# Expert loop of a hybrid decoder layer: both tasks of a pair scattered back together in the odd turns

## The chip, the core and the metric

The kernel runs on one core of one Trainium2 chip. Time is device time in microseconds (us) of one execution; the time before is the median of three runs, 1754.84 us. Engines are named as in the profile: PE (TensorE matrix products; PEld its weight loads), DVE (VectorE), ACT (ScalarE), POOL (GpSimd), SP (SyncE, which here only issues transfers; SPq is its queue).

## The reference, cut to what matters

The layer is a token mixer with a norm, then a mixture of experts with a norm. The change touches only the mixture:

```python
logits = (h @ router_w + router_b)
top_v, top_i = lax.top_k(logits, 4)                # 4 of 32 experts for each of 256 tokens
combine = sum(one_hot(top_i, 32) * softmax(top_v)) # weight of expert e for each token
for e in range(32):
    g = minimum(h @ w_gate[e] + b_gate[e], 7.0)
    u = clip(h @ w_up[e] + b_up[e], -7.0, 7.0)
    act = g * sigmoid(1.702 * g) * (u + 1.0)
    out = out + combine[:, e:e+1] * (act @ w_down[e] + b_down[e])
x = layer_norm(ALPHA * x + (1.0 + g2) * out, ln2_g, ln2_b)
```

D_MODEL is 2048, an expert's width 512, and everything is float32: 12 MiB of weights for each expert, 384 MiB in all.

## The kernel before, in words

The mixer and the router take the first 726 us. After them comes the expert loop. A **task** is one expert with at most 64 of its tokens (SLOTS); an expert with more tokens gets a further task behind the 32. In this run there are 33 tasks, numbered 0 to 32. Tokens are sorted to slots by products with 0/1 matrices: `gather` turns h into the 64 columns of a task (both tasks of a pair at once, in the odd turns), and `scatter` brings the 64 rows that the expert made back to the 256 tokens.

A **turn** X of PE is: gate and up products of task X in four pieces u = 0 to 3 (`gate_and_up`, L1073; each 16 recorded matmuls, on two 64-column halves of the array at once), and between them, for earlier tasks: the transposes of gate and up of X-1 (`turn_gate_up`), the transposed choice matrix of X-1 (`turn_choice`), the down products of X-1 in four parts c = 0 to 3 (`down`, L1120), the scatter of X-2 in four steps, one behind each piece (L1107), and in odd turns four pieces of the gather for the next pair (L1050). Even turns have no gather. Turns 2 to 29 are a loop over pairs (FULL = 14 rounds); turn 30 is written out, and turns 31 and 32 are a second loop, over single tasks, whose turns gather for one task each. The tail after turn 32 finishes tasks 31 and 32 and the last norm.

A scatter step takes one half of the tokens (128) and one half of the columns (1024). The 64 rows of a task lie twice on the partitions: partitions 0 to 63 hold some columns, 64 to 127 others. So a step is four products with 64 rows each, in pairs that use the two row halves of the array: `y_hi` with both halves, then `y_lo` with both halves (y is split in two fp32r numbers). DVE then adds each bank to the output with the token's weight (`add_back`, L2050, scalar `comb`).

Behind the down products of a task, at the start of the next turn, comes the **row chain**: DVE makes `y` from the down banks times 1 + g2 (L2074, two instructions of 512 columns), ACT rounds it to `y_hi` (L1196, two), DVE subtracts to `y_lo` (L2078, two). ACT works in written order, so its copy of the next gate and up result (`gu_sb`, L1196), for which `turn_gate_up` on PE waits (`gu_copied`), stands behind both `y_hi`.

SP issues the weights: 12 transfers of 1 MiB a task, each into its own slot of a ring of 12. A slot is refilled as soon as PE has used it (`gu_used`, `down_used`), always one task ahead for gate and up. All order is written by hand; engines meet by semaphores only.

## Time and profile before

| | us |
|---|---|
| median of 3 runs (1752.44 to 1755.14) | 1754.84 |
| the profiled execution, its own time | 1758.51 |
| its span, first to last instruction | 1756.8 |
| PE busy in it | 1644.9 |
| DVE busy | 959.3 |
| ACT busy | 503.4 |
| DMA queue q1, share of the 16 engines | 77.4% |

The profile is of one execution on the hardware. "Busy" is the time in which an engine worked on an instruction; for PE the ends are modelled, so a busy PE is not PE at its peak. Most of the span's second half is the expert loop. A wait is put down to the engine or transfer that ended last before it. The chain of waits follows the end of the program back to what released each step.

### The profile page before, as it was taken

How to read it: one execution, taken by the hardware profiler on the slowest of the kernel's cores; microseconds unless marked ns; L12 is line 12 of the kernel's file. 1: busy time of each engine (PE TensorE's matmuls, PEld its weight loads, DVE VectorE, ACT ScalarE, POOL GpSimd, SP SyncE). 2: the span in 40 equal slices, each digit the busy share in tenths (PEclk: the TensorE clock that was granted, in tenths of full speed). 3: DMA queues.
4: the chain of work that ended last, by engine and by line, in shares of the span. 5: the costliest groups of instructions: out<-in, count | busy, mean ns of one | idle time of the engine just before them, and what ended most of it. 6: DMA issues, size and time to landing. Idle time of an engine off the chain costs nothing.

```text
span 1756.8 us, 22540 instructions
## 1 busy us (share of the span) xinstructions
PE 1644.9 (94%) x8135; PEld 949.4 (54%) x8135; DVE 959.3 (55%) x1317; ACT 503.4 (29%) x862; POOL 75.1 (4%) x141
## 2 busy tenths in 40 slices
PE   2799999999999999799999999999999999999983
PEld 1667887888877887533444344434443344334441
DVE  6886788875777887444343433343334333433337
ACT  2333344543553433311221112112221221122121
POOL 3110000100001100000000000000000000000000
PEclk8798999999999999899999999999999999999996
DMA  9996899997758897889999999999999999999962
GB/s 385 388 408 192 313 376 344 333 333 241 282 186 316 319 354 268 318 305 389 426 427 427 427 428 427 427 427 427 427 428 427 427 427 427 427 427 427 426 259 124
DMA packets 136243, 638.84 MB, mean 364 GB/s; under 512 B 12178, under 2 KB 13650, under 8 KB 76514
## 3 DMA queue, kind: packets, MB, share of 16 engines
q1 hardware_dynamic: 119360, 545.88, 77.4%
q0 software_dynamic: 15088, 89.46, 13.5%
q10 hardware_dynamic: 1746, 2.82, 0.4%
q8 instruction: 33, 0.54, 0.1%
q14 instruction: 16, 0.13, 0.0%
HBM read 635.99 MB, written 2.14 MB: 363 GB/s over the span
## 4 chain that ended last, share of the span: by engine, by line
PE 84%; DMA 9%; DVE 4%; issue 1%; ACT 1%; ACTq 0%; SPq 0%; DVEq 0%
PE bank L1073 24%; PE bank L1120 12%; PE bank L726 11%; PE bank L727 10%; PE bank L728 10%; PE bank L1050 7%; DMA late<-in_w_up 6%; PE bank L1107 4%; PE bank L677 2%; DMA ada<-in_w_ada 1%; DMA raw<-in_w_in 1%; DVE acc L1554 1%; PE bank L1062 1%; DMA raw<-in_w_o 1%; PE bank L711 1%
## 5 line engine op out<-in xcount | busy, mean ns | idle before, releaser
L2050 DVE SCALAR_TENSOR_TENSOR out_acc<-bank,comb,out_acc 128x512 f32<-128x512 f32 x264 | 185.9, 746 | 428.7 <-PE bank L1107 428.6
L727 PE MATMUL bank<-raw_lo,hT_hi 128*128 128x512 f32 x704 | 280.3, 398 | 0.0
L1120 PE MATMUL bank<-late,act 128*64 128x512 f32 x1056 | 251.7, 608 | 2.8 <-DVE act L2067 2.8
L1453 ACT ACTIVATE tok_ab<-bank,shift_col,gain_col 128x128 f32<-128x128 f32 (+1 forms) x288 | 106.5, 450 | 349.1 <-PE bank L1050 310.5
L1073 PE MATMUL bank<-raw,tok_b 128*64 128x512 f32 x816 | 186.3, 598 | 0.2
L1073 PE MATMUL bank<-raw,tok_ab 128*64 128x512 f32 x768 | 173.8, 594 | 0.0
L1597 DVE TENSOR_TENSOR raw_lo<-raw,w_hi_a 128x1024 fp32r<-128x1024 f32 x104 | 125.6, 1222 | 80.6 <-ACT w_hi_a L1196 80.6
L1196 ACT ACTIVATE w_hi_a<-raw 128x1024 fp32r<-128x1024 f32 x104 | 109.8, 1060 | 205.8 <-PE bank L728 133.5
L1196 ACT ACTIVATE w_hi_b<-raw 128x1024 fp32r<-128x1024 f32 x104 | 109.3, 1061 | 156.3 <-PE bank L728 129.8
L726 PE MATMUL bank<-w_hi_a,hT_hi 128*128 128x512 f32 x352 | 142.9, 406 | 9.6 <-issue 4.4
L727 PEld LDWEIGHTS bank<-raw_lo,hT_hi 128*128 128x128 f32 x704 | 134.3, 191 | 30.0
L1050 PEld LDWEIGHTS bank<-sel,h 128*128 128x128 f32 x1024 | 121.2, 194 | 39.3 <-issue 25.9
L726 PE MATMUL bank<-w_hi_b,hT_hi 128*128 128x512 f32 x352 | 140.8, 400 | 1.4 <-DVE raw_lo L1597 1.3
L728 PE MATMUL bank<-w_hi_a,hT_lo 128*128 128x512 f32 x352 | 140.7, 400 | 0.0
L1597 DVE TENSOR_TENSOR raw_lo<-raw,w_hi_b 128x1024 fp32r<-128x1024 f32 x104 | 124.5, 1220 | 28.0 <-ACT w_hi_b L1196 27.3
L728 PE MATMUL bank<-w_hi_b,hT_lo 128*128 128x512 f32 x352 | 138.7, 394 | 0.0
L1120 PEld LDWEIGHTS bank<-late,act 128*64 128x64 f32 x1056 | 67.5, 137 | 124.5 <-issue 122.5
L1050 PE MATMUL bank<-sel,h 128*128 128x128 f32 x1024 | 133.2, 284 | 1.2 <-DVE sel L1988 1.2
L1073 PEld LDWEIGHTS bank<-raw,tok_ab 128*64 128x64 f32 x768 | 53.6, 137 | 105.1 <-issue 105.0
L1073 PEld LDWEIGHTS bank<-raw,tok_b 128*64 128x64 f32 x816 | 55.0, 136 | 97.5 <-issue 93.6
L2074 DVE SCALAR_TENSOR_TENSOR y<-g_cols,bank 128x512 f32<-128x512 f32 x66 | 42.4, 684 | 102.5 <-PE bank L1120 102.5
L726 PEld LDWEIGHTS bank<-w_hi_a,hT_hi 128*128 128x128 f32 x352 | 67.6, 192 | 29.9 <-issue 10.1
(308 smaller groups left out, 1782.0 us busy)
## 6 DMA issues: line engine op xcount, KB each, us to landing
late<-in_w_down SPq DMA_DIRECT2D x132, 1024.0 KB, 19.3
raw<-in_w_gate SPq DMA_DIRECT2D x99, 1024.0 KB, 17.9
raw<-in_w_up SPq DMA_DIRECT2D x99, 1024.0 KB, 20.0
raw<-in_w_in SPq DMA_DIRECT2D x72, 1024.0 KB, 7.2
raw<-in_w_ada POOLq DMA_DIRECT2D x40, 1024.0 KB, 7.0
late<-in_w_gate SPq DMA_DIRECT2D x33, 1024.0 KB, 17.8
late<-in_w_up SPq DMA_DIRECT2D x33, 1024.0 KB, 19.8
ada_b<-in_w_ada POOLq DMA_DIRECT2D x18, 1024.0 KB, 5.6
```

The lines of the kernel that those rows point to most:

```text
L726: pe.matmul(o, a_hi, hi, start=start, stop=False)
L727: pe.matmul(o, a_hi, lo, start=False, stop=False)
L728: return pe.matmul(o, a_lo, hi, start=False, stop=stop)
L1050: last = pe.matmul(bank[:, banks[b % 2], (c % 4) * P:(c % 4 + 1) * P], h2[:, tb, c * P:(c + 1) * P], sel[:, tb, :], start=(tb == 0), stop= ...
L1073: last = pe.matmul(bank[half * SLOTS:(half + 1) * SLOTS, odd, :], tok[:, u * KPU + kk, :], ring[2 * u + half][:, kk, :], start=(u == 0 and ...
L1107: last = pe.matmul(bank[:, banks[half], :], selT[rows, tb * P:(tb + 1) * P], part[rows, i, :], start=(part is y_hi), stop=(part is y_lo))
L1120: last = pe.matmul(bank[half * SLOTS:(half + 1) * SLOTS, 2 + n // 2, :], act[:, c, :], ring[GU + c][:, n, :], start=(c == 0), stop=(c == F ...
L1196: return act_.activation(dst, src, ACT.Copy, **k)
L1453: last = act_.activation(dst(k), src[:, :, c, :], ACT.Identity, scale=gain_col[:, k:k + 1], bias=shift_col[:, k:k + 1])
L1597: dve.tensor_tensor(lo_half(n), raw_half(n), w_hi_half(n).bitcast(F32), ALU.subtract).then_inc(w_lo_ready, 1)
L2050: dve.scalar_tensor_tensor(out=o, in0=bank[:, banks[half], :], scalar=comb[:, tb, bass.ds(X, 1)], in1=o, op0=ALU.mult, op1=ALU.add).then_i ...
L2074: dve.scalar_tensor_tensor(out=y[:, i, :], in0=g2_cols[:, i, :], scalar=1.0, in1=bank[:, 2 + i, :], op0=ALU.add, op1=ALU.mult).then_inc(y_ ...
```

## The change

Both tasks of a pair are now scattered by the same products. Their rows lie side by side: partitions 0 to 63 hold the even task, 64 to 127 the odd one, all 2048 columns each (`pair_y`, `pair_hi`, `pair_lo`, 8 KB a partition each, two of them where the dead x and its neighbour lay). In even turns nothing is scattered; in odd turns X there are four steps for the pair (X-3, X-2), each of four products with 128 rows, behind the pieces u = 1, 2, 3 and behind down part c = 2. Since two tasks share a product, the token's weight can no longer be applied as the bank is added; it is applied per slot in the row chain. The weights per slot come from two more small products with the choice matrix (`turn_pair_choice`), copied by ACT to `weight` in four copies of 64 partitions. The row chain of a task now writes 64 partitions: two `pair_y` of 1024 columns, two `pair_hi`, two `pair_lo`. DVE adds 8 banks a pair, unweighted, instead of 16 weighted. 1 is added to g2 once ahead of the loop. The loop has 13 rounds; turns 28 and 29 are written out, task 28 and all later ones use the old single form. Turns 30 to 32 and the tail do the same work as before.

```diff
-FULL = E // 2 - 2
+FULL = E // 2 - 3
+SINGLE = E - 4
...
+        pair_y = place("pair_y", [P, 2, 2, COLS], at=56 * KB)
+        pair_hi = place("pair_hi", [P, 2, 2, COLS], F32R, at=o_hT)
+        pair_lo = place("pair_lo", [P, 2, 2, COLS], F32R, at=48 * KB)
+        y, y_hi, y_lo = [t[:, 0, :, :] for t in (pair_y, pair_hi, pair_lo)]
...
+            def turn_pair_choice(X):
+
+                pe.wait_ge(sel2_ready, X + 2)
+                pe.wait_ge(biased, X + 1)
+                for tb in range(TB):
+                    T(bank[:, 4, tb * P:(tb + 1) * P], sel2[:, tb, :])
+                for tb in range(TB):
+                    last = pe.matmul(bank[:, 4, SEQ:SEQ + 2], sel2[:, tb, :], comb[:, tb, bass.ds(X, 2)],
+                                     start=(tb == 0), stop=(tb == TB - 1))
+                last.then_inc(selT_done, 2)
+
+            def scatter_pair(X, step):
+
+                tb, i = step // 2, step % 2
+                if step == 0:
+                    pe.wait_ge(y_lo_ready, X * 2 + 2)
+                    pe.wait_ge(selT_copied, X + 1)
+                if not (isinstance(X, int) and X == 1 and step == 0):
+                    pe.wait_ge(scatter_added, X * 8 + (4 * step - 8))
+                for part in (pair_hi, pair_lo):
+                    for half in range(2):
+                        last = pe.matmul(bank[:, 5 + half, :], selT[:, tb * P:(tb + 1) * P], part[:, half, i, :],
+                                         start=(part is pair_hi), stop=(part is pair_lo))
+                last.then_inc(scattered, 2)
...
                     if u == 0:
-                        turn_gate_up(X - 1)
+                        turn_gate_up(X - 1, 1 if paired and not odd else 0)
...
-                    if scatters:
+                    if scatters and not paired:
                         scatter(X - 2, u)
+                    if scatters and paired and odd and u:
+                        scatter_pair(X - 2, u - 1)
...
                     if u == GUP - 1:
-                        turn_choice(X - 1)
+                        if chooses or not paired:
+                            turn_choice(X - 1)
+                        elif odd:
+                            turn_pair_choice(X - 1)
                     for c in DOWN_AFTER[u]:
                         down(X - 1, c)
+                        if scatters and paired and odd and c == 2:
+                            scatter_pair(X - 2, 3)
...
+            def pair_choice_out(X):
+
+                act_.wait_ge(selT_done, X + 2)
+                if not (isinstance(X, int) and X == 0):
+                    act_.wait_ge(scattered, X * 4)
+                    act_.wait_ge(y_ready, X * 2)
+                copy(selT[:, :], bank[:, 4, 0:SEQ])
+                for task in range(2):
+                    rows = slice(task * SLOTS, (task + 1) * SLOTS)
+                    for half in range(2):
+                        last = copy(weight[half * SLOTS:(half + 1) * SLOTS, task:task + 1], bank[rows, 4, SEQ + task:SEQ + task + 1])
+                last.then_inc(selT_copied, 2)
+
+            def pair_rows_hi(X, task):
+
+                if task == 0 and not (isinstance(X, int) and X == 0):
+                    act_.wait_ge(scattered, X * 4)
+                rows = slice(task * SLOTS, (task + 1) * SLOTS)
+                for half in range(2):
+                    act_.wait_ge(y_ready, X * 2 + (half + 1))
+                    copy(pair_hi[rows, half, :, :], pair_y[rows, half, :, :]).then_inc(y_hi_ready, 1)
...
+            def choose_pair(X):
+
+                if not (isinstance(X, int) and X == 0):
+                    dve.wait_ge(selT_done, X)
+                for j in range(2):
+                    for tb in range(TB):
+                        ins = dve.tensor_scalar(sel2[:, tb, j * SLOTS:(j + 1) * SLOTS], slot_id[:, :],
+                                                pos1[:, tb, bass.ds(X + j, 1)], None, ALU.is_equal)
+                ins.then_inc(sel2_ready, 2)
+
+            def add_back_pair(X, step):
+
+                tb, i = step // 2, step % 2
+                dve.wait_ge(scattered, X * 4 + (2 * step - 2))
+                for half in range(2):
+                    n = 2 * i + half
+                    o = out_acc[:, tb, n * COLS:(n + 1) * COLS]
+                    dve.tensor_tensor(o, bank[:, 5 + half, :], o, ALU.add).then_inc(scatter_added, 2)
+
+            def pair_rows(X, task):
+
+                dve.wait_ge(down_used, X * FC + FC)
+                dve.wait_ge(selT_copied, X + 2 - task)
+                if not (isinstance(X, int) and X == 0):
+                    dve.wait_ge(y_lo_ready, X * 2)
+                rows = slice(task * SLOTS, (task + 1) * SLOTS)
+                for half in range(2):
+                    side = slice(half * SLOTS, (half + 1) * SLOTS)
+                    dve.scalar_tensor_tensor(out=pair_y[rows, half, :, :], in0=bank[side, 2:4, :], scalar=weight[side, task:task + 1],
+                                             in1=g2_cols[side, :, :], op0=ALU.mult, op1=ALU.mult).then_inc(y_ready, 1)
+                for half in range(2):
+                    dve.wait_ge(y_hi_ready, X * 2 + (half + 1))
+                    dve.tensor_tensor(pair_lo[rows, half, :, :], pair_y[rows, half, :, :], pair_hi[rows, half, :, :].bitcast(F32),
+                                      ALU.subtract).then_inc(y_lo_ready, 1)
...
-            choose(0)
+            choose_pair(0)
...
             dve.wait_ge(g2_in_cols, 32)
+            chain(dve.tensor_scalar(g2_cols[:, :, :], g2_cols[:, :, :], 1.0, None, ALU.add))
             for i in range(GU):
```

On PE, the end of an odd turn of the loop (behind piece u = 3), before. `sel` with `ident` is the choice matrix being transposed, `sel` with `h` the gather:

```order
L1103 REGISTER_ALU
L1107 MATMUL bank<-y_hi,selT 128x512 x2
L1107 MATMUL bank<-y_lo,selT 128x512 x2
L1047 REGISTER_ALU
L1050 MATMUL bank<-sel,h_125 128x128 x8
L677 MATMUL bank<-ident,sel_165 128x128 x2
L1120 MATMUL bank<-late_171,act 64x512 x4
L1120 MATMUL bank<-late_172,act 64x512 x4
```

The same place now, from the gather on (a scatter step with `pair_hi` and `pair_lo` stands ahead of it, as before with `y_hi` and `y_lo`):

```order
L1053 MATMUL bank<-sel,h_125 128x128 x8
L680 MATMUL bank<-ident,sel_166 128x128 x2
L1105 ISA
L1105 MATMUL bank<-comb,sel_166 128x2
L1105 ISA
L1105 MATMUL bank<-comb,sel_166 128x2
L1148 MATMUL bank<-late_172,act 64x512 x4
L1116 REGISTER_ALU
L1119 MATMUL bank<-pair_hi,selT 128x512 x2
L1119 MATMUL bank<-pair_lo,selT 128x512 x2
L1148 MATMUL bank<-late_173,act 64x512 x4
```

The last scatter step of the pair now stands between down parts 2 and 3, and the small products for the weights behind the transposes; a scatter step is still four products, and there are four of them in a pair of turns where there were eight.

On DVE, in turn 1, from the norm of x to the first row chain, before (`out_acc` is the start value of the output, eight pieces, each freeing a bank for PE):

```order
L1952 SCALAR_TENSOR_TENSOR x<-x,mv,row_ln1g 128x2048
L1954 SCALAR_TENSOR_TENSOR x<-x,rstd,row_ln1b 128x2048
L2116 SCALAR_TENSOR_TENSOR out_acc<-x,bank 128x512 x8
L2074 SCALAR_TENSOR_TENSOR y<-g_cols,bank 128x512 x2
L2078 TENSOR_TENSOR y_lo<-y,y_hi 128x512 x2
```

The same place now:

```order
L2020 SCALAR_TENSOR_TENSOR x<-x,mv,row_ln1g 128x2048
L2022 SCALAR_TENSOR_TENSOR x<-x,rstd,row_ln1b 128x2048
L2223 TENSOR_SCALAR g_cols<-g_cols 128x1024
L2228 SCALAR_TENSOR_TENSOR out_acc<-x,bank 128x512 x8
L2139 SCALAR_TENSOR_TENSOR pair_y<-bank,weight,g_cols 64x1024 x2
L2143 TENSOR_TENSOR pair_lo<-pair_y,pair_hi 64x1024 x2
```

The addition to g2 stands ahead of the eight output pieces, and the row chain has instructions of twice the length on half the partitions.

## Rows read from the trace of the kernel before

**Rows 1.** The page's 40 slices of the span: GB/s.
```profile
GB/s 385 388 408 192 313 376 344 333 333 241 282 186 316 319 354 268 318 305 389 426 427 427 427 428 427 427 427 427 427 428 427 427 427 427 427 427 427 426 259 124
```

**Rows 2.** Busy time by stretch: PE, PEld, DVE, ACT, POOL, clock, DMA share, GB/s.
```profile
1438.01:1496.95 58.94, 57.98 (x302) 24.25 (x302) 21.84 (x42) 11.76 (x27) 0.00 (x0) 1.00 1.01 427
```

**Rows 3.** Chain of waits, expert loop: start us, us, what.
```profile
832.94 1.98 PE bank L1050 x16
890.64 1.98 PE bank L1050 x16
...
1341.84 3.65 PE bank L1073 x16
...
1496.95 21.49 DMA late<-in_w_up
...
1555.85 21.52 DMA late<-in_w_up
```

**Rows 4.** Waits of PE from 797 to 1700: total us, times, longest.
```profile
PE bank L1073 <- DMA late<-in_w_up: 3.9, 5, 0.9
```

**Rows 5.** Timeline of PE, task 29: start us, us, what [idle].
```profile
1577.51 3.65 PE L1073 MATMUL bank<-late,tok_b 128*64 128x512 f32 x16 [0.90 <-DMA late<-in_w_up]
...
1581.68 0.50 PE L1107 MATMUL bank<-y_hi,selT 64*128 64x512 f32 x2
1582.02 0.40 PE L1107 MATMUL bank<-y_lo,selT 64*128 64x512 f32 x2
1582.47 3.65 PE L1073 MATMUL bank<-raw,tok_b 128*64 128x512 f32 x16
...
1610.58 1.89 PE L1073 MATMUL bank<-late,tok_ab 128*64 128x512 f32 x8
```

**Rows 6.** Timeline around the start of task 31.
```profile
1637.46 0.58 ACT L1196 ACTIVATE gu_sb<-bank 128x512 f32<-128x512 f32 x1
...
1638.28 5.35 PE L1073 MATMUL bank<-late,tok_b 128*64 128x512 f32 x16 [2.72 <-ACT gu_sb L1196]
```

**Rows 7.** Timeline of PE, projections: products of 128 rows.
```profile
400.16 0.40 PE L726 MATMUL bank<-w_hi_a,hT_hi 128*128 128x512 f32 x1
400.40 0.40 PE L727 MATMUL bank<-raw_lo,hT_hi 128*128 128x512 f32 x1
```

**Rows 8.** Timeline, end of an odd turn and start of an even one.
```profile
912.56 3.60 PE L1073 MATMUL bank<-late,tok_ab 128*64 128x512 f32 x16
...
912.78 1.28 DVE L2074 SCALAR_TENSOR_TENSOR y<-g_cols,bank 128x512 f32<-128x512 f32 x2 [4.38 <-PE bank L1120]
...
913.56 1.17 ACT L1196 ACTIVATE y_hi<-y 128x512 fp32r<-128x512 f32 x2 [2.82 <-DVE y L2074]
...
916.10 0.66 PE L677 MATMUL bank<-ident,gu_sb 128*128 128x128 f32 x4
```

**Rows 9.** Groups by form: xcount, busy us, mean ns.
```profile
L1196 ACT ACTIVATE w_hi_a<-raw 128x1024 fp32r<-128x1024 f32 x104 | 109.8, 1060 | 205.8 <-PE bank L728 133.5 <-DMA raw<-in_w_in 48.8 <-DMA raw<-in_w_o 15.8
...
L2061 DVE TENSOR_SCALAR guT<-guT 128x256 f32<-128x256 f32 x33 | 9.7, 294 | 1.1
...
L1940 DVE TENSOR_SCALAR h<-x,mv,rstd 128x1024 f32<-128x1024 f32 x4 | 4.7, 1216 | 0.1
```

**Rows 10.** Timeline of DVE near the end: two of 1024 elements.
```profile
1746.26 2.48 DVE L2154 SCALAR_TENSOR_TENSOR out_acc<-out_acc,rstd,row_ln2b 128x1024 f32<-128x1024 f32 x2
```

**Rows 11.** Timeline, task 1 and the start of task 2.
```profile
753.92 0.74 DVE L1988 TENSOR_SCALAR sel<-slot_id,pos 128x64 f32<-128x64 f32 x4
...
759.22 0.48 DVE L2040 TENSOR_SCALAR sel<-slot_id,pos 128x128 f32<-128x128 f32 x2
...
764.12 2.35 DVE L1954 SCALAR_TENSOR_TENSOR x<-x,rstd,row_ln1b 128x2048 f32<-128x2048 f32 x1
...
800.94 0.34 SPq L497 DMA_DIRECT2D late<-in_w_gate  x1
...
805.77 0.33 SPq L497 DMA_DIRECT2D raw<-in_w_gate  x1
```

More of the change, by code:

```diff
@@ L213, in layer @@
         g2_cols = place("g2_cols", [P, 2, COLS], at=o_hT + 8 * KB)
-        y = place("y", [P, 2, COLS], at=o_hT + 12 * KB)
-        y_hi = place("y_hi", [P, 2, COLS], F32R, at=o_hT)
-        y_lo = place("y_lo", [P, 2, COLS], F32R, at=o_hT + 4 * KB)
+        pair_y = place("pair_y", [P, 2, 2, COLS], at=56 * KB)
+        pair_hi = place("pair_hi", [P, 2, 2, COLS], F32R, at=o_hT)
+        pair_lo = place("pair_lo", [P, 2, 2, COLS], F32R, at=48 * KB)
+        y, y_hi, y_lo = [t[:, 0, :, :] for t in (pair_y, pair_hi, pair_lo)]
+        weight = place("weight", [P, 2], at=o_hT + 137 * KB + 256)
         gu_sb = place("gu_sb", [P, FE], at=o_hT + 120 * KB)
@@ L1122, in down, with turn @@
                 last.then_inc(down_used, 1)
-            def turn(X, odd, scatters=True, g=None, gather=gather, biases=False):
+            def turn(X, odd, scatters=True, g=None, gather=gather, biases=False, paired=False, chooses=False):
                 if odd:
@@ L1172, in _ @@
             pe.wait_ge(tables_done, 1)
-            turn(1, 1, False, 1, biases=True)
+            turn(1, 1, False, 1, biases=True, paired=True)
             pe.wait_ge(bias_copied, GU)
@@ L1176, in _ @@
             with pe.Fori(0, FULL) as q:
-                turn(q * 2 + 2, 0, True, q + 2)
-                turn(q * 2 + 3, 1, True, q + 2)
+                turn(q * 2 + 2, 0, True, q + 2, paired=True)
+                turn(q * 2 + 3, 1, True, q + 2, paired=True)
+            turn(SINGLE, 0, True, PAIRS - 1, paired=True)
+            turn(SINGLE + 1, 1, True, PAIRS - 1, paired=True, chooses=True)
             turn(E - 2, 0, True, PAIRS)
@@ L1495, in rows_hi, with turn @@
                     copy(y_hi[:, i, :], y[:, i, :]).then_inc(y_hi_ready, 1)
-            def turn(X, odd, g=None):
+            def pair_choice_out(X):
[16 more added lines that the diff above has]
+                    copy(pair_hi[rows, half, :, :], pair_y[rows, half, :, :]).then_inc(y_hi_ready, 1)
+            def turn(X, odd, g=None, paired=False, chooses=False):
                 gate_up_out(X - 1, 1 - odd)
@@ L1504, in turn @@
                     tokens_out(g)
-                choice_out(X - 1)
-                rows_hi(X - 1)
+                if chooses or not paired:
+                    if chooses:
+                        act_.wait_ge(scattered, (X - 1) * 4)
+                    choice_out(X - 1)
+                    rows_hi(X - 1)
+                else:
+                    if odd:
+                        pair_choice_out(X - 1)
+                    pair_rows_hi(X - 1, 1 - odd)
             tokens_out(0, (6, 7))
@@ L1513, in _ @@
             act_.wait_ge(tables_done, 1)
-            turn(1, 1, 1)
+            turn(1, 1, 1, paired=True)
             singles = act_.value_load(turns_i[0:1, 0:1], min_val=1, max_val=EXTRA + 1)
             with act_.Fori(0, FULL) as q:
-                turn(q * 2 + 2, 0, q + 1)
-                turn(q * 2 + 3, 1, q + 2)
+                turn(q * 2 + 2, 0, q + 1, paired=True)
+                turn(q * 2 + 3, 1, q + 2, paired=True)
+            turn(SINGLE, 0, PAIRS - 2, paired=True)
+            turn(SINGLE + 1, 1, PAIRS - 1, paired=True, chooses=True)
             turn(E - 2, 0, PAIRS - 1)
@@ L2073, in rows_lo @@
                 for i in range(2):
-                    dve.scalar_tensor_tensor(out=y[:, i, :], in0=g2_cols[:, i, :], scalar=1.0, in1=bank[:, 2 + i, :],
-                                             op0=ALU.add, op1=ALU.mult).then_inc(y_ready, 1)
+                    dve.tensor_tensor(y[:, i, :], bank[:, 2 + i, :], g2_cols[:, i, :], ALU.mult).then_inc(y_ready, 1)
                 for i in range(2):
@@ L2082, in task_of, with turn @@
                 return dve.value_load(task_i[0:1, bass.ds(X, 1)], min_val=0, max_val=E - 1)
-            def turn(X, odd, adds=True, single=False):
-                choose(X - 1)
+            def turn(X, odd, adds=True, single=False, paired=False, chooses=False):
+                if chooses or not paired:
+                    choose(X - 1)
+                elif odd:
+                    choose_pair(X - 1)
                 activate(X - 1, task_of(X - 1))
-                if adds:
+                if adds and not paired:
                     for step in range(4):
                         add_back(X - 2, step)
+                if paired and odd:
+                    for step in range(4):
+                        add_back_pair(X - 2, step)
                 if single:
@@ L2099, in turn @@
                         select(X + 2)
-                rows_lo(X - 1)
+                if chooses or not paired:
+                    rows_lo(X - 1)
+                else:
+                    pair_rows(X - 1, 1 - odd)
             dve.wait_ge(tables_done, 1)
@@ L2117, in _ @@
                                          op0=ALU.mult, op1=ALU.add).then_inc(bias_copied, 1)
-            rows_lo(0)
+            dve.wait_ge(bias_copied, GU)
+            pair_rows(0, 0)
             singles = dve.value_load(turns_i[0:1, 0:1], min_val=1, max_val=EXTRA + 1)
             with dve.Fori(0, FULL) as q:
-                turn(q * 2 + 2, 0)
-                turn(q * 2 + 3, 1)
+                turn(q * 2 + 2, 0, paired=True)
+                turn(q * 2 + 3, 1, paired=True)
+            turn(SINGLE, 0, paired=True)
+            turn(SINGLE + 1, 1, paired=True, chooses=True)
             turn(pairs_end, 0)
```

4 lines of the change are left out of this document (2 added, 2 removed).

## The prediction

> **What bounds the kernel now.** I read the page's slices first: from slice 20 of 40 on, the core's transfers run at 426 to 428 GB/s without a break until the last three slices [rows 1]. PE also looks full there, so the two must be told apart. A stretch of one pair of turns near the end has the DMA engines at a share of 1.01 and PE busy 57.98 of 58.94 us [rows 2]. The chain of waits then gives the two periods. Early in the loop it runs through PE alone, and a pair lasts 890.64 - 832.94 = 57.70 us. Late, every pair has a 21.5 us leg through `in_w_up`, and a pair lasts 1555.85 - 1496.95 = 58.90 us [rows 3]. A pair loads 24 transfers of 1 MiB, 25.17 MB, and 25.17 MB at 427 GB/s is 58.9 us: that is the period of the transfers. So PE needs 57.70 us a pair, the transfers 58.93, and the transfers are never idle in the loop even while PE sets the pace. PE starts the loop with a lag behind them, and gains 1.23 us a pair on it. From the wait at 1341.84 us [rows 3] it has caught up. PE waits for a transfer only five times, 3.9 us in all, 0.9 at most [rows 4], once in each of the last pairs, ahead of the odd task.
>
> From this: whatever PE saves inside the loop can't end the loop earlier. The last odd task of a pair, 29, starts when its weights land, at 1577.51 [rows 5]; I call that D. What follows D does set the end: odd turn 29 takes 1610.58 - 1577.51 = 33.07 us on PE [rows 5], even turn 30 about 24.9, and turn 31 starts at 1638.28 after 2.72 us for ACT's `gu_sb` [rows 6], 60.77 us behind D, while its weights are due 58.9 behind D. So at the end PE and its row chain bind, not the transfers. The end moves by the shift of D plus the change in turn 29.
>
> **The scatter products.** Before, two products of 64 rows run together, and such a couple takes 1582.02 - 1581.68 = 0.34 us; a step is 0.67, and a pair of turns has eight steps, 5.3 us. After, a step is four products of 128 rows. Fp32r products of that size follow each other in the projections at 400.40 - 400.16 = 0.24 us (0.232 over a longer stretch) [rows 7], so a step is 0.94 us, and a pair has four: 3.8. The saving is 1.5 us a pair, not half of 5.3. Bounds of a step: 0.67 (no dearer than the four products of 64 rows) to 1.34 (each 128-row product as dear as a couple). I take 0.94, the nearest row, same type and shape. The even turn also has four changes of shape between products fewer, which I don't price. The two small products for the weights take the place of a transpose of the choice matrix, even.
>
> The page "TensorEngine Tiling (Array Packing)" of the Trainium skill (Theoretical Speedup) says that tiles of at most 64 rows give up to twice the speed. By that in full, a 128-row product costs what a couple costs, a step doubles to 1.34 us, and the saving of the change on PE is nil. The trace has the couple at 0.34 and the full product at 0.24, so the packing gives 1.4 times, and the rule in full is the first rival.
>
> **The row chain.** This is a cost. PE starts the next turn at 912.56, `y` on DVE starts at 912.78, the first `y_hi` on ACT at 913.56, and PE's transposes run at 916.10, 3.5 us into the turn, as soon as piece 0 is done: ACT had the copy ready [rows 8]. Now each instruction has 1024 columns on 64 partitions. Two DVE instructions of 1024 take 2.48 us [rows 10]; one of ACT takes 1.06 [rows 9]. So, counted from the turn's start: `pair_y` done at 1.5 and 2.7, `pair_hi` at 2.6 and 3.85, `gu_sb` (0.58) at 4.35, and PE goes on 0.24 later, as in [rows 6] (1637.46 + 0.58 to 1638.28): 4.6 instead of 3.5. PE stands 1.0 us in each paired turn. If 64 partitions halved the time, nothing; if the strided write cost more, 1.5. I take 1.0, since rows go by columns. Queued behind: `turn_gate_up`, piece 1 and so the refill of its slot. DVE ends `pair_lo` at about 5.0, then four choice instructions (0.74 for 0.48 [rows 11]), and the activation is ready some 8.0 into the turn; PE asks for it at 9.4 (odd) or 8.5 (even): covered, with 0.5 to spare in the even turn.
>
> PE's pair is then 57.7 - 5.3 + 3.8 + 2.0 = 58.2 us. Still under 58.93, so the transfers keep the pace and D only moves as the transfers do. Before, PE caught up with four pairs to spare (1577.51 - 1341.84 is four times 58.9), after nine pairs at 1.23: a lag of 11 us at the first odd turn of the loop, and some 9 now, since turn 2 gets shorter. Over 13 pairs PE must win 9 / 13 = 0.7 us each: cover gone, it decides D from 58.2 us a pair, just where I put it, and each 0.1 us more is then 1.3 us. The unpriced changes of shape are on the safe side of that.
>
> DVE's adds fall from 16 to 8; DVE waits for PE in the loop, worth nothing. ACT's four weight copies (about 0.2 each) and `selT` stand between scatter step 3 and the end of down part 3, 1.8 us of PE: 1.1 to 1.3 us, hidden by half a microsecond.
>
> **Ahead of the loop.** Here the transfers are not saturated, so delays are paid. DVE in turn 1 holds up PE. `choose_pair(0)` costs 0.74 - 0.48 = 0.26 us [rows 11]. The addition to g2 is 1024 columns with a constant. A constant-scalar instruction of 256 columns takes 0.294 us; one with two scalars per partition, of 1024, 1.216 [rows 9]. It stands right behind the norm's last instruction, which ends at 766.5 [rows 11]. From 0.4 to 1.2; scaling the nearer row past a start of 0.15 gives 0.7, plus 0.1 to drain. Sum 1.05 us for DVE, PE and every later load of turn 1. In turn 2 the row chain delays piece 1 by a further 0.8 us, though the scatter step of 0.67 there is gone (both are in that 0.8). The load behind piece 1 was issued at 805.77, 4.8 us behind the one before (800.94) [rows 11], just as two transfers of 2.46 us each run out; so the queue can stand empty for up to 0.8. I take 0.55 (0 to 0.9). D moves by +1.6 us (0.4 to 2.2).
>
> The page "VectorE: DVE Perf Modes" of the Trainium skill (The perf-mode tier table) says that a float32 `tensor_scalar` with all operands in SBUF runs at twice the plain rate. By it the addition would be near 0.7 us, by the plain rate 1.2; the 0.294 us row agrees with the first.
>
> **Behind D.** Turn 29 uses pair steps. Piece 1 waited for its weights until 4.96 us into the turn (1582.47) [rows 5]; now the transposes end at 5.2, so +0.2. Then three single steps go (2.0) and four pair steps come (3.8): +1.8, and a change of shape in the middle of the down products, +0.1. Turn 29 is +2.1 us (1.0 with cheap steps, 3.7 with dear ones). Turns 30 to 32 and the tail are as before, with slack on the transfers' side.
>
> **Sum.** +1.6 + 2.1 = +3.7 us. The profiled execution took 1758.51, so its like would take 1762.2; it lies 3.7 above the median of the runs, 1754.84, and against that median I expect 1758.5. Terms at their ends give +1.4 to +5.9, 1756.2 to 1760.7. A change of 0.2% (3.5 us) is about what a measurement can tell here; the forecast sits on that line.
>
> **Rivals.**
> 1. A 128-row product costs as much as the couple. Four steps at 1.34 make the pair 59.8 us, 1.6 above the 58.2 at which PE decides D: 13 x 1.6 = 21 us, turn 29 +3.7: +26, 1781; with the steps at 1.15, half of that, +13. For it: packing is meant to be parallel. Against: [rows 7].
> 2. The stands at the turn's start lower PE's clock. After 2.72 us of idleness piece 0 took 5.35 us instead of 3.65 [rows 6]; after 0.90 it didn't [rows 5]. Now there are two stands close together, 1.0 for the weights and 1.0 for `gu_sb`. If one turn start in two loses 1.7 us, the pair is 59.9, as in 1; if only turn 29 does, +5.4: 1760.
> 3. The small costs are absorbed: the empty queue in turn 2 isn't empty, the g2 step hides. Then D moves by under 0.5 and turn 29 by 1.0: +1.5, 1756.3.
> 4. Faster. The 58.93 us is not a floor of the transfers, but follows PE's own refills. Then a shorter PE pair would count, from the point where it falls below 57.7: with the stands hidden (`pair_y` at half the time) it is 57.7 - 1.5 = 56.2, and 14 pairs save 21 us, less 3.7: about 1737. For it: transfers are issued only as PE frees slots. Against: 427 GB/s and a share of 1.01 in every slice, with 57.7 and 58.9 alike. If the change didn't apply at all in the loop, the time would be 1755; the written order shows it does.
>
> **Chances.** Forecast 0.62; rival 1 0.10; rival 2 0.10; rival 3 0.12; rival 4 0.06. Of the forecast's case a little over half lies above the 3.5 us line. Slower by over 0.2%: 0.34 + 0.10 + 0.09 = 0.53. Faster by over 0.2%: 0.06. Within: 0.41. The range runs from 1753.5, which takes in rival 3, to 1768, which takes in the mild form of rival 2, half of rival 1 (+13), and a pair up to 0.7 us too dear for its cover; the rest of rival 1 and rival 4 stay outside.
>
> **What would show it.** Right: a GB/s row at 427 in the loop; scatter products of 128 rows 0.23 to 0.25 us apart; PE waiting for ACT's `gu_sb` about 1.0 us in each paired turn; late pairs of 58.9 us with a wait for `in_w_up` near 1 us; turn 29 about 35.2 us long; the g2 step near 0.7 us. Wrong: pairs over 58.9 us, granted clock under 1.00 in the loop, no wait for `gu_sb`, or an end of turn 29 at its old distance from D.

## The result and the profile after

The changed kernel takes 1760.7 us (median of 20 runs, 1757.78 to 1765.51), the kernel before 1756.68 us (20 runs, 1752.44 to 1759.33). The ratio is 1.0027, with an interval of 1.0019 to 1.0034: 4.7 us slower by the ratio, 4.0 by the medians. The forecast was +3.7 us: 1758.5 against the 1754.84 of the three runs known then, 1760.4 against the median of 20. The profiled execution of the changed kernel took 1757.96 us (span 1756.2). That is less than the 1758.51 of the profiled execution before. So the totals of the two profiles don't show the difference. The kernels have to be compared by stretches.

The page of the changed kernel, its 40 slices (GB/s):

```profile
GB/s 386 389 407 232 311 377 339 339 313 242 282 175 330 316 363 251 333 282 404 423 427 427 427 427 427 427 427 427 427 427 427 427 427 427 427 427 426 426 250 124
```

The row answers to [rows 1]: the transfers run at 427 GB/s through the loop, as before. Busy time by stretch, for a pair of turns late in the loop (PE, PEld, DVE, ACT, POOL busy, granted clock, DMA share, GB/s):

```profile
1464.95:1523.23 58.28, 56.32 (x289) 24.86 (x290) 20.44 (x35) 14.14 (x30) 0.00 (x0) 1.00 1.01 427
```

What PE waited for from 797 to 1700 us (total, times, longest):

```profile
PE bank L680 <- ACT gu_sb L1233: 27.5, 28, 1.0
PE bank L1076 <- ACT tok_b L1233: 3.3, 1, 3.3
PE bank L1076 <- ACT gu_sb L1233: 2.7, 1, 2.7
```

A pair lasts 58.28 us, with PE 56.32 busy and 1.96 idle: exactly the two stands of 0.98 on `gu_sb` (a stand is a time in which PE waits, idle). The wait for `in_w_up` [rows 4] is gone. The chain of waits holds no transfer in the loop, where that of before had the leg through `in_w_up` late in the loop [rows 3]. It runs through PE and, at the start of each paired turn, leaves it for the row chain: `pair_y` on DVE, then `gu_sb` on ACT. Rows of one pair, and the row of PE again 58.28 us later (start, us, what):

```profile
878.42 1.30 DVE pair_y L2139
...
880.83 0.61 ACT gu_sb L1233
...
882.13 3.58 PE bank L1076 x16
...
940.41 3.58 PE bank L1076 x16
```

So PE's pair rose from 57.70 to 58.28 us and the transfers' pair is 58.9 as before, but PE never catches up with them. The scatter step, on PE (start, us, what; first a step ahead of `down`, then one ahead of the gather):

```profile
827.37 0.73 PE L1119 MATMUL bank<-pair_hi,selT 128*128 128x512 f32 x2
827.93 0.63 PE L1119 MATMUL bank<-pair_lo,selT 128*128 128x512 f32 x2
828.50 1.94 PE L1148 MATMUL bank<-late,act 128*64 128x512 f32 x8
...
835.93 0.73 PE L1119 MATMUL bank<-pair_hi,selT 128*128 128x512 f32 x2
836.50 0.62 PE L1119 MATMUL bank<-pair_lo,selT 128*128 128x512 f32 x2
836.96 1.95 PE L1053 MATMUL bank<-sel,h 128*128 128x128 f32 x16
```

From the start of `pair_hi` to the start of what follows it is 1.13 us ahead of `down` and 1.03 ahead of the gather; the forecast had 0.94. A row holds two products. Inside a step the second product starts 0.33 us behind the first (827.37 to 827.70, with the row taken apart), the third and the fourth 0.23 behind the one before.

The row chain at the start of odd turn 29, all engines (an arrow says what the idle time ahead ended on):

```profile
1576.28 3.60 PE L1076 MATMUL bank<-late,tok_b 128*64 128x512 f32 x16
...
1576.50 2.60 DVE L2139 SCALAR_TENSOR_TENSOR pair_y<-bank,weight,g_cols 64x1024 f32<-64x1024 f32 x2 [13.98 <-PE bank L1148]
...
1577.81 1.05 ACT L1233 ACTIVATE pair_hi<-pair_y 64x1024 fp32r<-64x1024 f32 x1 [17.07 <-DVE pair_y L2139]
...
1579.13 1.05 ACT L1233 ACTIVATE pair_hi<-pair_y 64x1024 fp32r<-64x1024 f32 x1 [0.27 <-DVE pair_y L2139]
...
1580.21 0.60 ACT L1233 ACTIVATE gu_sb<-bank 128x512 f32<-128x512 f32 x1
...
1580.86 0.66 PE L680 MATMUL bank<-ident,gu_sb 128*128 128x128 f32 x4 [0.98 <-ACT gu_sb L1233]
```

Two instructions of DVE and two of ACT, each with 64 partitions and 1024 columns, stand ahead of `gu_sb`, and PE goes on 4.58 us into the turn, at 1580.86. In [rows 8] it was 3.54.

A ledger of the loop, from the starts of `gate_and_up` on PE. "T1" is the start of turn 1. `before_again`, `before_tail` and `after_short` are runs told below; up to turn 29 the first two have the code of before.

| us | T1 to T29 | of it turn 1 | turn 29 | T31 to end |
|---|---|---|---|---|
| before | 823.42 | 43.07 | 33.07 | 118.52 |
| before_again | 824.77 | 44.70 | 33.05 | 116.81 |
| before_tail | 822.03 | 43.06 | 33.08 | |
| after | 826.09 | 45.97 | 35.55 | 116.65 |
| after_short | 826.06 | 46.03 | 35.54 | 116.82 |

Turn 29 starts 2.7 us later than the mean of the three loops of before (1.3 later than the slowest, 4.1 than the fastest), and turn 29 itself is 2.5 us longer. The last column hides it in this pair of profiles: the same code behind T31 took 118.5 in one profile and 116.7 in the other. This is the first piece of turn 31 behind its stand of 2.7 us, 5.35 us in [rows 6] and 3.65 here. Turn 1 also differs between profiles of one code, 43.07 and 44.70. Both are told in the last section.

### The profile page after: what moved, and what is told of

It reads as the page before. It is cut to its first block, busy times and chain, and to the rows that moved or that the text cites. A ratio compares the mean times of both kernels' runs of the same rounds, so it can differ in the third digit from the quotient of the medians.

```text
span 1756.2 us, 21801 instructions
## 1 busy us (share of the span) xinstructions
PE 1620.9 (92%) x7939; PEld 958.2 (55%) x7939; DVE 940.5 (54%) x1206; ACT 536.6 (31%) x904; POOL 75.1 (4%) x141
## 4 chain that ended last, share of the span: by engine, by line
PE 82%; DVE 7%; issue 4%; DMA 4%; ACT 2%; ACTq 1%; DVEq 0%
PE bank L1076 21%; PE bank L1148 14%; PE bank L729 10%; PE bank L730 10%; PE bank L731 10%; PE bank L1053 7%; PE bank L1119 4%; PE bank L680 2%; DVE pair_y L2139 2%; DMA raw<-in_w_in 2%; DMA ada<-in_w_ada 1%; ACT gu_sb L1233 1%; DVE acc L1622 1%; PE bank L1065 1%; DMA raw<-in_w_o 1%
## 5 line engine op out<-in xcount | busy, mean ns | idle before, releaser
L2128 DVE TENSOR_TENSOR out_acc<-bank,out_acc 128x512 f32<-128x512 f32 x112 | 72.1, 685 | 311.7 <-PE bank L1119 311.7
L2139 DVE SCALAR_TENSOR_TENSOR pair_y<-bank,weight,g_cols 64x1024 f32<-64x1024 f32 x56 | 71.9, 1283 | 213.6 <-PE bank L1148 212.7
L1233 ACT ACTIVATE w_hi_a<-raw 128x1024 fp32r<-128x1024 f32 x104 | 110.0, 1060 | 201.8 <-PE bank L731 138.3
L1233 ACT ACTIVATE pair_hi<-pair_y 64x1024 fp32r<-64x1024 f32 (+1 forms) x66 | 65.0, 991 | 291.2 <-DVE pair_y L2139 277.5
L1053 PE MATMUL bank<-sel,h 128*128 128x128 f32 x1024 | 129.5, 280 | 1.2 <-DVE sel L2056 1.2
```

Source lines behind the costliest of these rows:

```text
L1053: last = pe.matmul(bank[:, banks[b % 2], (c % 4) * P:(c % 4 + 1) * P], h2[:, tb, c * P:(c + 1) * P], sel[:, tb, :], start=(tb == 0), stop= ...
L1233: return act_.activation(dst, src, ACT.Copy, **k)
L2128: dve.tensor_tensor(o, bank[:, 5 + half, :], o, ALU.add).then_inc(scatter_added, 2)
L2139: dve.scalar_tensor_tensor(out=pair_y[rows, half, :, :], in0=bank[side, 2:4, :], scalar=weight[side, task:task + 1], in1=g2_cols[side, :, ...
```

## The experiments

The theory of the forecast is: the start of turn 29 is bound by the transfers, delayed ahead of the loop, and the length of turn 29 comes on top. Its rival, formed on the profile after, says that PE with its stands at 58.28 us a pair is what sets the start of turn 29, so that the stands on `gu_sb` are the cost. The first four runs tell them apart.

**gu_first.** The changed kernel, with ACT's copy for the transposes (`gu_sb`) ahead of the row chain in the paired turns; only turn 1 keeps the old place for the copy of task 0:

```diff
-                gate_up_out(X - 1, 1 - odd)
+                if not copied:
+                    gate_up_out(X - 1, 1 - odd)
...
                 if odd:
                     tokens_out(g)
+                if paired:
+                    gate_up_out(X, odd)
                 if chooses or not paired:
```

> The changed kernel, with ACT's copy of a task's gate and up result (gu_sb) ahead of the row chain in the paired turns, so that PE's transposes no longer stand behind pair_hi. Theory (transfers are the floor of the loop): the 1.0 us stands vanish, PE's pair falls from 58.3 to about 56.3 us, but late pairs last 58.9 us and show a wait for in_w_up of about 2 us; the whole is only 1 to 2.5 us faster than the changed kernel, ratio to the kernel before 1.0012 to 1.0022. Rival (PE's own pair time sets the loop's end): 14 pairs at 2.0 us less, about 27 us faster than the changed kernel, ratio about 0.988. Rival (clock): a wait of 2 us for the weights lowers the clock, piece 0 takes 5.3 us, ratio above 1.003.

Measured: 1761.2 us, ratio 1.0024 (1.0015 to 1.0033) to before: not told apart from the changed kernel. The gain of 1 to 2.5 us expected here did not show. What PE of this kernel waited for in the same stretch:

```profile
PE bank L1076 <- DMA late<-in_w_up: 16.0, 11, 1.6
PE bank L1076 <- DMA raw<-in_w_up: 7.9, 11, 0.7
PE bank L1076 <- ACT tok_b L1233: 3.3, 1, 3.3
PE bank L1076 <- ACT gu_sb L1233: 2.8, 1, 2.8
PE bank L1148 <- DVE act L2173: 0.4, 1, 0.4
```

The 27.5 us of stands on `gu_sb` are gone, and 23.9 us of waits for weights stand in their place. From T1 to T29 it is 826.32 us, against 826.09. So the transfers are a floor, and the changed kernel reaches turn 29 about when it would if PE never stood. The rival falls as the cause of the loss: PE sets the pace there, but behind it the transfers would set the same.

**g2_pool.** The changed kernel, with the addition to g2 on POOL instead of DVE:

```diff
+            pool.wait_ge(g2_in_cols, 32)
+            pool.tensor_scalar(g2_cols[:, :, :], g2_cols[:, :, :], 1.0, None, ALU.add).then_inc(g2_plus, 1)
...
-            dve.wait_ge(g2_in_cols, 32)
-            chain(dve.tensor_scalar(g2_cols[:, :, :], g2_cols[:, :, :], 1.0, None, ALU.add))
+            dve.wait_ge(g2_plus, 1)
```

> The changed kernel, with the addition of 1 to g2 on POOL right behind its transfer, instead of on DVE in turn 1. Theory: PE's stand in turn 1 falls from 4.4 to 3.7 us, and with it the stretch at the lower clock behind it; turn 1 gets 0.7 to 2.2 us shorter (46.0 to 43.8 to 45.3 us), the end moves by the same, ratio to the kernel before 1.0014 to 1.0023. Rival (the delay of turn 1 is swallowed by slack later in the loop): turn 1 shorter, end unchanged, ratio 1.0027.

Measured: 1759.45 us, ratio 1.0016 (1.0006 to 1.0025). The interval overlaps that of the changed kernel, so the time alone doesn't settle it. Two rows of this kernel's timeline, the addition on POOL and PE in turn 1:

```profile
734.15 2.78 POOL L676 TENSOR_SCALAR g_cols<-g_cols 128x1024 f32<-128x1024 f32 x1 [9.91 <-DMA g_cols<-mod_rows]
...
768.48 2.63 PE L1191 MATMUL bank<-bdown,combT 32*128 32x512 f32 x4 [3.68 <-DVE out_acc L2230]
```

POOL is done at 736.93, and DVE comes to its wait for it at 767.7, some 30 us later. PE's stand in turn 1 is 3.68 us, against 4.41 in the changed kernel (below), and turn 1 lasts 45.28 us against 45.97; T1 to T29 is 825.31, 0.8 less. The trace says that the step on DVE costs 0.7 us, and that all of it reaches turn 29: from the start of turn 2 to that of turn 29 the two kernels take 780.03 and 780.12 us.

**before_short.** The kernel before, with one of a task's twelve transfers (the fourth of `down`) cut to half, so that in the loop a pair moves 24.1 MB instead of 25.2. Half of that slot keeps older weights, so this kernel does not compute the layer:

```diff
-                ring_load(GU + c, down_unit(e, c))
+                if short and c == 3:
+                    sp.dma_start(ring[GU + c][:, 0:2, :], down_unit(e, c)[:, 0:2, :]).then_inc(ring_landed[GU + c], 16)
+                else:
+                    ring_load(GU + c, down_unit(e, c))
```

> The kernel before, with the fourth down transfer of each task in the loop cut to 512 KB, so a pair moves 23 MiB for 24 and half of that slot keeps old weights. Theory (transfers set the late pairs): all pairs last 57.7 us, no wait for in_w_up, task 29 starts some 5.4 us earlier after the loop's begin, ratio 0.996 to 0.9975. Rival (PE sets the end): unchanged, ratio 1.000.

Measured: 1752.09 us, ratio 0.9974 (0.9965 to 0.9983). T1 to T29 is 819.58 us, 2.5 to 5.2 less than in the three loops of before. Part of that spread is turn 1; from the start of turn 2 on it is 4.1 to 5.4 less, where 5.4 was expected. Busy time of this kernel in a stretch of 60 us in the loop:

```profile
1250.00:1310.00 60.00, 60.00 (x320) 25.87 (x320) 21.84 (x42) 11.75 (x27) 0.00 (x0) 1.00 1.00 415
```

PE is busy all of it, and the rate falls to 415 GB/s, close to what PE asks for (24.1 MB in 57.7 us is 418): with shorter transfers the kernel before is bound by PE at 57.7 us.

**after_short.** The same cut in the changed kernel.

> The changed kernel with the same cut of the fourth down transfer. Theory: its pairs are PE's own 58.28 us already, so nothing changes in the loop, ratio to the kernel before 1.002 to 1.003; set against the kernel before with the same cut, it is 8 to 10 us slower, since the transfers no longer hide PE's 0.58 us a pair. Rival (the changed kernel is bound by transfers): faster by some 5 us, ratio 0.9995.

Measured: 1761.12 us, ratio 1.0027 (1.0018 to 1.0036), the time of the changed kernel, and 9.0 us more than before_short. Busy time of this kernel in the same stretch:

```profile
1250.00:1310.00 60.00, 58.04 (x296) 25.43 (x293) 20.45 (x34) 15.33 (x34) 0.00 (x0) 1.00 0.99 415
```

Here PE is idle for 1.96 us, its two stands, and T1 to T29 stays at 826.06. So in the changed kernel PE also is a floor, at 58.28 a pair. With gu_first this is the full reading: in the changed kernel two floors lie almost level at turn 29. Take away either and the other holds. The profiles put them 0.3 us apart, but where the transfers set the pace the same stretch repeats less well than that: from the start of turn 2 to turn 29 it is 778.97, 780.07 and 780.35 us in the three loops of before. So they are level to about a microsecond.

**gu_first_short.** Both edits at once, to see whether the floors are only these two. Like the two before, it does not compute the layer.

> The changed kernel with both edits at once: ACT's gu_sb copy ahead of the row chain, and the fourth down transfer of each task in the loop cut to 512 KB (half of that slot keeps old weights). Theory (two floors, PE's and the transfers', nearly level; only lowering both moves the end): PE's pair is 56.3 us and the transfers' 23/24 of 58.93, 56.5 us, so 13 pairs end about 24 us earlier than with the short transfer alone or with the copy alone; ratio to the kernel before 0.987 to 0.990. Rival (the single edits did nothing because something else holds the loop at 58.3): again 1.002 to 1.003.

Measured: 1734.99 us, ratio 0.9874 (0.9859 to 0.9889); T1 to T29 is 800.25 us, 25.8 less. A pair is 1441.92 - 1385.61 = 56.31 us, as PE's timeline has it:

```profile
1385.61 3.61 PE L1079 MATMUL bank<-late,tok_b 128*64 128x512 f32 x16
...
1441.92 3.61 PE L1079 MATMUL bank<-late,tok_b 128*64 128x512 f32 x16
```

Busy time in the same 60 us as above:

```profile
1250.00:1310.00 60.00, 60.00 (x306) 26.14 (x304) 23.60 (x38) 15.48 (x36) 0.00 (x0) 1.00 1.01 427
```

PE is full at 56.3 us a pair and the transfers are back at 427 GB/s. This is what the change saves on PE: 57.7 - 56.3 = 1.4 us a pair, where the forecast had 1.5. It is worth nothing while 25.17 MB a pair have to come.

**before_again.** The kernel before, profiled once more, to know how far two profiles of one code lie apart in turn 1 and behind turn 31.

> The kernel before, unchanged, for a second profile of it. Theory (turn 1 of the first profile, 43.07 us, had luck with the clock behind its stand of 3.4 us, against 44.67 in the same code with the short transfer): turn 1 is 43 to 45 us long, and turn 31 onwards takes 118.5 or 116.7 us, depending on whether piece 0 of turn 31 takes 5.35 or 3.65 us. Rival (these are fixed properties of each kernel): 43.07 and 118.5 again.

Measured: 1756.25 us (one execution; span 1754.5). PE's timeline at turns 29 and 31:

```profile
1576.94 3.65 PE L1073 MATMUL bank<-late,tok_b 128*64 128x512 f32 x16 [0.85 <-DMA late<-in_w_up]
...
1637.69 3.65 PE L1073 MATMUL bank<-late,tok_b 128*64 128x512 f32 x16 [2.72 <-ACT gu_sb L1196]
```

Behind the same 2.72 us stand as in [rows 6], the same 16 products took 3.65 us, not 5.35. Turn 1 took 44.70 us, not 43.07. So a difference of under 2 us in a stretch behind a stand says nothing about the change by itself. Of the two cases of the expectation, it is the first: neither 43.07 nor 118.5 is a fixed property of the kernel.

**before_tail.** A stand of 2.7 us ahead of turn 31 and one of 3.3 ahead of turn 32 are there in both kernels, and since they lie behind the last wait for the transfers, they count at the end. The kernel before, with ACT's copies for PE ahead of its row chain in turns 30 to 32:

```diff
+                if early:
+                    gate_up_out(X, odd)
                 choice_out(X - 1)
                 rows_hi(X - 1)
...
-            turn(E - 2, 0, PAIRS - 1)
-            gate_up_out(E - 2, 0)
+            turn(E - 2, 0, PAIRS - 1, early=True)
...
                 gate_up_out(X, 1)
+                tokens_b(i + PAIRS)
                 rows_hi(X - 1)
-                tokens_b(i + PAIRS)
```

> The kernel before, with ACT's order changed in turns 30 to 32 only: gu_sb of turn 30 ahead of its row chain, tok_b of each single task ahead of its row chain. Theory (from task 29 on PE and ACT bind, not the transfers): the stand ahead of turn 31 falls from 2.7 us to the 0.9 that the weights leave, the one ahead of turn 32 (3.3 us) goes, and so do the two pieces at 5.35 us instead of 3.65; 5 to 8.5 us faster than before, ratio 0.995 to 0.997. Rival (the transfers still hold turns 31 and 32): under 2 us, ratio above 0.999.

Measured: 1749.11 us (1746.64 to 1749.47), ratio 0.9953 (0.9939 to 0.9966): 8.3 us faster than before by the ratio, and the fastest of the kernels here that load all of the weights. T29 to T31 is 58.93 us, where it was 60.77, and T31 to the end 111.72, where it was 116.8 to 118.5. PE's timeline of this kernel at the starts of turns 31 and 32:

```profile
1635.98 3.65 PE L1073 MATMUL bank<-late,tok_b 128*64 128x512 f32 x16 [0.88 <-DMA late<-in_w_up]
...
1668.85 3.60 PE L1073 MATMUL bank<-late,tok_b 128*64 128x512 f32 x16
```

Turn 31 now waits for its weights, 58.9 us behind turn 29: the period of the transfers. The stand ahead of turn 32 (3.28 us in before) is gone, and both first pieces take 3.6 us, where 5.35 was seen.

**pair_all.** The changed kernel with g2_pool, gu_first and that tail together.

> The changed kernel with g2 on POOL, gu_sb ahead of the row chain in the paired turns, and the ACT order of turns 30 to 32 as in the last experiment. Theory: the stands at the turns' starts go, the transfers set task 29 as before, but turn 1 is still 0.3 us and turn 29 2.2 us longer than in the kernel before; so it is 5 to 8 us faster than the changed kernel, ratio to the kernel before 0.997 to 0.999, and 2 to 4 us slower than the kernel before with the same tail. Rival (the pair form gains something once its stands are gone): at or below the time of the kernel before with the same tail.

Measured: 1751.35 us (1749.8 to 1752.38), ratio 0.9969 (0.9956 to 0.9981). Against the changed kernel that is 9.4 us, more than the 5 to 8 expected; by the two profiles 1.5 of it lies ahead of turn 29, 3.1 between turns 29 and 31 and 4.8 behind. It is faster than before by its tail, and still 2.2 us slower than before_tail by the medians; all six of its runs are slower than all five of before_tail. T1 to T29 is 824.61 against 822.03 (turn 1: 45.29 against 43.06, of which 1.7 is the clock, as told under "Ahead of the loop" below), and turn 29 is 35.32 against 33.08, part of which the wait at turn 31 gives back (T29 to T31: 60.13 against 58.93). So with the stands gone and the g2 step off DVE, the pairwise scatter still has nothing to give this kernel.

## Why the forecast held, and where its steps were off

**The bound.** Right. That what PE saves in the loop can't end the loop earlier, and that the end moves by the shift of D plus turn 29, was the argument. gu_first (transfers a floor) and the saving of 1.4 us a pair that only gu_first_short turns into time bear it out. Rival 4, that the transfers follow PE, falls with gu_first: PE had 27.5 us less to stand, and waited 23.9 us for weights instead.

**The scatter step.** The mechanism was right (a 128-row product does not cost what a couple of 64 rows costs), the term too small: 0.94 forecast, 1.13 (two steps of a pair, ahead of `down`) and 1.03 to 1.04 (the two ahead of the gather) measured, 4.34 us a pair instead of 3.8. I had taken all products of a step at the spacing of the rest, and no price for going over to the next kind of product. The second comes 0.33 behind the first, the third and fourth 0.23 each, the gather 0.24 behind the fourth and `down` 0.34. On the page "TensorEngine Tiling (Array Packing)" of the Trainium skill, Theoretical Speedup gives up to twice the speed for tiles of at most 64 rows; by the rows here a couple takes 0.34 where two products one behind the other would take 0.46, by an estimate from the 0.23, so 1.4 times.

**PE's pair.** 58.2 forecast, 58.28 measured, but its terms were not all right. The step's price adds 0.5. The choice products are even, as forecast: the even turn lost 0.37 of transposes (875.82 to 876.19 before), the odd one gained 0.34 (from 0.31 to 0.65, 907.37 to 908.02). The even turn without scatter has four changes of shape fewer, which I had called unpriced and safe: in the trace `down` follows the piece after 3.48 us (917.96 to 921.44), where the scatter followed it after 3.58 before (859.65 to 863.23), 0.1 each and 0.35 a pair. The odd turn went from 32.90 to 35.90 us, the even one from 24.80 to 22.38. So 0.5 too little for the steps and 0.35 left out for the changes of shape almost cancel.

**The row chain.** Right in its mechanism and its sum: 4.6 forecast, 4.58 measured; stands of 1.0 forecast, 28 of 0.98 measured. Two small errors cancel in the sum: `gu_sb` is ready 4.53 us into the turn instead of 4.35 (1580.21 + 0.60), and PE follows 0.05 behind it instead of 0.24. The time goes by columns, and half the partitions save nothing. The groups by form of the changed kernel (count | busy us, mean ns | idle):

```profile
L2139 DVE SCALAR_TENSOR_TENSOR pair_y<-bank,weight,g_cols 64x1024 f32<-64x1024 f32 x56 | 71.9, 1283 | 213.6 <-PE bank L1148 212.7
...
L1233 ACT ACTIVATE pair_hi<-pair_y 64x1024 fp32r<-64x1024 f32 x56 | 59.1, 1056 | 277.5 <-DVE pair_y L2139 277.5
...
L1233 ACT ACTIVATE weight<-bank 64x1 f32<-64x1 f32 x56 | 9.1, 163 | 0.5
```

The last row answers the price that I had put at about 0.2 us for a weight copy: 0.163, and hidden, since the list of waits above names no other wait in the paired turns.

**Late pairs.** This step missed. I had forecast late pairs of 58.9 us with a wait near 1 us, PE having caught up the lag of 9 us with 0.7 us a pair. It gained 58.93 - 58.28 = 0.65 us a pair, 8.5 over 13 pairs, and arrives at turn 29 just when the transfers do, with no wait at all. The text had the point where that turns ("PE decides from 58.2 a pair"); PE's pair came out 0.08 beyond it. That cost nothing that the runs can tell, and this was luck: D by PE is 826.09, D by the transfers (gu_first) 826.32. Another 0.1 us a pair would have been 1.3 us.

**Ahead of the loop.** The forecast had 1.05 us for DVE in turn 1, and +1.6 in all for D. The stand of PE in turn 1 went from 3.42 to 4.41 us, +0.99: the term was right. The rows of the changed kernel, DVE and PE:

```profile
762.86 0.69 DVE L2223 TENSOR_SCALAR g_cols<-g_cols 128x1024 f32<-128x1024 f32 x1
...
764.33 3.77 PE L1188 MATMUL bank<-bdown,combT 32*128 32x512 f32 x4 [4.41 <-DVE out_acc L2228]
768.03 3.37 PE L1148 MATMUL bank<-late,act 128*64 128x512 f32 x8
...
776.90 1.98 PE L1188 MATMUL bank<-bdown,combT 32*128 32x512 f32 x4
```

The addition took 0.69 us and held up the next instruction by 0.73 (762.86 to 763.59), where the forecast had 0.8. The rest of the 0.99 is `choose_pair(0)`: with the addition gone, in g2_pool, the stand is still 3.68 us, 0.26 above that of before.

But turn 1 became longer by 1.3 us at least (against before_again) and 2.9 at most. The four products behind the stand show why the two figures differ: they took 3.77 us here, and 1.98 when they come without a stand, because the granted clock is low behind it. It is low in the kernel before too, but not for the same time in each execution. The 10 us from the end of the stand, in before, before_again and the changed kernel (PE, PEld, DVE, ACT, POOL busy, granted clock, share, GB/s):

```profile
767.25:777.25 10.00, 10.00 (x40) 4.20 (x42) 1.91 (x3) 1.50 (x4) 0.00 (x0) 0.83 0.69 263
...
765.33:775.33 10.00, 10.00 (x34) 4.27 (x36) 1.92 (x3) 0.86 (x3) 0.00 (x0) 0.66 0.59 220
...
764.33:774.33 10.00, 10.00 (x34) 4.23 (x36) 1.92 (x3) 0.90 (x3) 0.00 (x0) 0.67 0.38 150
```

With levels of 0.50 and 1.00, a mean of 0.83 over 10 us is 3.4 us at the lower level, and one of 0.66 is 6.8; the 3.4 us more at half the clock cost 1.7 us. So the fair partner of the changed kernel's turn 1 (45.97) is that of before_again (44.70): 1.3 us longer, of which 0.99 is the stand and 0.34 the choice products at the turn's end (they are even over a pair, but turn 1 has only the dearer half). With 1.7 us taken off where before had the shorter stretch, D moves by 1.0, 1.3 and 2.4 us against the three loops of before, 1.6 in the mean, which is the forecast's figure. It is there in part by luck: the forecast had no 0.34 for turn 1, and it had 0.55 for an empty queue in turn 2, which no run took apart. Behind turn 1 the changed kernel takes 780.12 us to turn 29, before 779.8 in the mean, with 1.4 us between its three profiles. Whether the change itself makes the longer stretch at the lower level more frequent is not shown: all six profiles with the changed code have it, and two of the four with the turn 1 of before.

"VectorE: DVE Perf Modes" of the Trainium skill (The perf-mode tier table) has a float32 `tensor_scalar` from SBUF at twice the plain rate; by that the addition takes about 0.7 us, an estimate, and the trace agrees with 0.69.

**Turn 29.** 35.2 forecast, 35.55 measured, +2.5 instead of +2.1. Piece 1 starts 5.17 into the turn instead of 4.96 (+0.2, as forecast). The four steps took 4.34 instead of 3.8; the step's price again.

**The rivals.** Rival 1 is out: a 128-row product at 0.23, not 0.34, and the pair at 58.28. Rival 2 is out in the loop (clock 1.00 behind stands of 0.98 us; piece 0 of turn 29 takes 3.60), but its mechanism acts in turn 1, in both kernels, where I hadn't placed it. Rival 3 is out: turn 29 isn't +1.0.

The sum: as the ledger stands, D 2.7 by the means (forecast 1.6) and turn 29 2.5 (2.1) make 5.2 us, against 4.0 by the medians and 4.7 by the ratio. At a like clock D is 1.6, and the sum 4.1. The forecast's +3.7 is close to both; the term that is clearly mis-sized is the scatter step: 0.54 us over the four of turn 29, of which the forecast had 0.1 as a change of shape.

## What to carry to other kernels

Before an engine's work is cut, see whether the transfers would let it go faster: here the saving of 1.4 us a pair met a floor of 58.9 us, while the work that the change added stood at the two places where nothing covered it, ahead of the loop and behind the last wait. Look for the last place where the floor releases the work, and edit behind it: moving ACT's copy for PE ahead of its row chain in the last three turns gave 8.3 us, more than any edit in the 28 turns of the loop that kept all of the weights. Where two floors lie level, taking away one shows nothing; only both edits together (gu_first_short) showed what they held back. And before a stretch behind a stand is charged to a change, compare the granted clock in both profiles.

## What the runs showed of the hardware

Behind a stand of PE the clock is not the same from one execution to the next. The 5 us of turn 1 behind the stand, in the changed kernel (PE, PEld, DVE, ACT, POOL busy, granted clock, share, GB/s):

```profile
766.00:771.00 5.00, 5.00 (x11) 1.10 (x9) 1.38 (x2) 0.00 (x0) 0.00 (x0) 0.50 0.14 61
```

0.50 is the lower of the two levels, 1.2 GHz, held over all of it. What it costs, over the profiles (the four `bdown` products take 1.98 us without a stand; the clock is the mean over the 10 us from the end of the stand):

| stand in turn 1, us | kernel | these products, us | clock | turn 1, us |
|---|---|---|---|---|
| 3.42 | before | 2.33 | 0.83 | 43.07 |
| 3.42 | before_tail | 2.23 | 0.83 | 43.06 |
| 3.42 | before_again | 3.07 | 0.66 | 44.70 |
| 3.42 | before_short | 2.47 | 0.66 | 44.67 |
| 3.68 | g2_pool | 2.63 | 0.66 | 45.28 |
| 3.68 | pair_all | 2.61 | 0.66 | 45.29 |
| 4.41 | after | 3.77 | 0.67 | 45.97 |
| 4.41 | after_short | 3.31 | 0.66 | 46.03 |
| 4.41 | gu_first_short | 3.43 | 0.66 | 46.04 |
| 4.32 | gu_first | 3.20 | 0.66 | 45.94 |

So the length of the stand is not all: 3.42 us gave turns 1.6 us apart, and that is what 3.4 us more at half the clock cost. At turn 31 it is the same. Behind the stand of 2.7 to 2.8 us the first piece took about 5.3 us in before, before_short and g2_pool, and 3.65 in before_again, after, gu_first, after_short and gu_first_short. Behind the stand of 3.3 us ahead of turn 32 it was low in all eight (0.77 over the 7.3 us around the first piece). Behind the stands of 0.98 us the clock was 1.00 throughout. What decides between the two at one stand's length, these runs leave open; that it takes no change of the code is shown, since the code of before has both.

The second finding is the price of half the array and half the partitions. A couple of 64-row products takes 0.34 us, a product of 128 rows 0.23 us behind its like. Both do the same number of rows and columns, so the full product is the cheaper, but the ends of a step (0.1 to 0.2 us above four times 0.23) eat part of it. And half the partitions are no saving on DVE or ACT: on DVE one of 64x1024 took 1283 ns, where two of 128x512 took 1.28 us [rows 8]; on ACT one of 64x1024 took 1056 ns and one of 128x1024 1060 [rows 9].
